# Moving two query projections, the output transposes and a trailing sum in a fused attention and pooling layer

**Profiler page.** The page is one execution under the profiler, slowest core; times in us unless marked ns, Lnnn a source line. Parts: engine busy times, 40 slices in busy tenths (PEclk is TensorE's granted clock), DMA queues, the critical chain, the costliest instruction groups (busy, mean ns, idle before and its releaser), DMA issues.

```text
span 1345.0 us, 25620 instructions; the slowest of 8 cores (1341.1 to 1345.0 us)
## 1 busy us (share of the span) xinstructions
PE 1278.8 (95%) x7817; PEld 671.3 (50%) x7968; DVE 776.1 (58%) x1432; ACT 787.1 (59%) x1569; POOL 168.1 (12%) x305
## 2 busy tenths in 40 slices
PE   4789999999998999999998999999999899999996
PEld 1444545546544454554644455464554445455463
DVE  0557656373386847456258666727437575654825
ACT  2245655657645475765864556575665456566493
POOL 3011110200203030020111102010020201101000
PEclk9899999999999999999999999999999999999999
DMA  9953334041241404223034232403304142330301
GB/s 159 224 130 79 87 64 103 5 121 42 28 138 26 135 7 105 60 55 112 1 64 102 64 103 48 118 2 94 72 5 122 41 108 58 77 89 1 126 2 63
DMA packets 28499, 102.17 MB, mean 76 GB/s; under 512 B 3536, under 2 KB 3664, under 8 KB 27600
## 3 DMA queue, kind: packets, MB, share of 16 engines
q1 hardware_dynamic: 22320, 77.64, 19.4%
q0 software_dynamic: 6048, 22.87, 11.7%
HBM read 89.82 MB, written 33.55 MB: 92 GB/s over the span
## 4 chain that ended last, share of the span: by engine, by line
PE 89%; DVE 3%; DMA 3%; issue 2%; ACT 1%; POOL 1%; DVEq 0%; ACTq 0%; POOLq 0%; SPq 0%
PE pb L340 37%; PE pb L502 17%; PE pb L427 9%; PE pb L467 8%; PE pb L465 7%; PE pb L370 5%; PE pb L364 2%; PE pb L360 2%; DMA w_in_bf<-w_in 1%; DMA Vaug<-w_ut 1%; ACT pT L583 1%; PE pb L484 1%; DVE on L786 1%; PE pb L331 1%; DVE qr L729 0%
## 5 line engine op out<-in xcount | busy, mean ns | idle before, releaser
L340 PE MATMUL pb<-xT,w_in_bf 128*128 128x512 bf16 x2370 | 554.7, 382 | 33.4 <-DMA xT<-x_tr 15.4
L340 PEld LDWEIGHTS pb<-xT,w_in_bf 128*128 128x128 bf16 x2432 | 235.2, 98 | 303.9 <-issue 38.4
L583 ACT ACTIVATE pT<-pb 128x512 bf16<-128x512 f32 (+1 forms) x576 | 316.2, 574 | 40.3 <-PE pb L467 13.7
L502 PE MATMUL pb<-w_out_bf,yT 128*128 128x512 bf16 x1007 | 223.1, 379 | 4.4 <-DVE yT L804 2.1
L427 PEld LDWEIGHTS pb<-Vaug,pT 128*128 128x128 bf16 x2176 | 166.8, 98 | 116.6 <-issue 14.4
L427 PE MATMUL pb<-Vaug,pT 128*128 128x129 bf16 x2176 | 218.1, 221 | 5.0 <-POOL pT L311 4.1
L467 PE MATMUL pb<-qr,kdup 128*128 128x512 bf16 (+3 forms) x640 | 215.3, 348 | 2.9
L784 DVE RECIPROCAL rs<-pb 128x2 f32<-128x2 f32 x128 | 21.7, 170 | 320.2 <-PE pb L427 309.1
L465 PE MATMUL pb<-qn,Kn 128*128 128x512 bf16 (+3 forms) x585 | 200.9, 344 | 0.0
L315 POOL TENSOR_SCALAR_AFFINE_SELECT pT<-pT 128x128 bf16<-128x128 bf16 x128 | 45.7, 358 | 998.5 <-ACT pT L583 998.5
L502 PEld LDWEIGHTS pb<-w_out_bf,yT 128*128 128x128 bf16 x1024 | 97.7, 97 | 120.7 <-issue 6.9
(11 more groups left out here) (93 smaller groups left out, 1147.8 us busy)
## 6 DMA issues: line engine op xcount, KB each, us to landing
xres<-x SPq DMA_DIRECT2D x64, 512.0 KB, 8.5
out<-xres SPq DMA_DIRECT2D x63, 512.0 KB, 2.7
xT<-x_tr POOLq DMA_DIRECT2D x32, 512.0 KB, 9.1
scrX<-positions SPq DMA_DIRECT2D x16, 256.0 KB, 9.5
w_in_bf<-w_in POOLq DMA_DIRECT2D x2, 1024.0 KB, 39.3
w_out_bf<-w_out POOLq DMA_DIRECT2D x1, 2048.0 KB, 70.1
Vaug<-w_ut SPq DMA_DIRECT2D x1, 2048.0 KB, 17.7
Kn<-w_uq SPq DMA_DIRECT2D x1, 1536.0 KB, 34.3
```

Of the source, the lines that this page charges most:

```text
L340: m = pe.matmul(banks[bank][:], lhsT=w_in_bf[:, ORDER[i], kc, :], rhs=xT[:, n % 2, kc, :], start=(kc == 0), stop=(kc == 7))
L502: m = pe.matmul(banks[RING[k]][:], lhsT=yT[:, c, tt * 128:(tt + 1) * 128], rhs=w_out_bf[:, c, half * 512:(half + 1) * 512], start=(c == 0) ...
L583: act.activation(out=pT[:, step % 4, c0:TG], in_=banks[s % 4][:, c0:TG], func=AF.Exp, scale=SCALE).then_inc(a_exp, 1)
```

**Starting point.**

| what | before |
|---|---|
| time, median of three | 1345.33 us |
| profiled execution, its own time | 1346.01 us |
| span of its slowest core | 1345.0 us |
| TensorE matmuls busy | 1278.8 us (95%) |
| VectorE busy | 776.1 us (58%) |
| ScalarE busy | 787.1 us (59%) |
| GpSimd busy | 168.1 us (12%) |
| share of TensorE in the chain that ended last | 89% |
| mean granted TensorE clock of that core | 0.993 |

**Reference program.**

```python
h = x @ w_in                                      # 1024 -> 2368 columns
x_q, x_kv, k_rope_raw, gate_a, u_pool, gate_b = jnp.split(h, splits, axis=-1)

# mixer A: 4 heads, head width 128 + 64 rotary, causal over 2048 tokens
q = (rms_norm(x_q, q_norm_g) @ w_uq).reshape(B, S, 4, 192)
kv = (rms_norm(x_kv, kv_norm_g) @ w_ukv).reshape(B, S, 4, 256)
s = (q_nope @ k_nope.T + rope(q_rope) @ rope(k_rope_raw).T) * 192 ** -0.5
y_a = (softmax(where(mask, s, neg)) @ v) * silu(gate_a)

# mixer B: 4 channel groups, trailing windows 2/4/8/16
pooled = (cs[hi] - cs[lo]) / cnt - u_pool         # trailing mean minus token
y_b = (pooled @ pool_w) * pool_scale * silu(gate_b)

mix = concatenate([y_a, y_b]) @ w_out
x = layer_norm(2 ** 0.25 * x + mix, ln_g, ln_b)
```

**Modification.** Five things move; the work itself stays the same. The query projections of heads 2 and 3 (`second` 12 and 13) leave `MIDDLE` and stand behind the third score step, in banks 7 and 6. Weighted values and scores wait for the queries of their own head instead of all. The transposes of the head outputs stand ahead of the sixth early projection instead of behind it, with bank 2 in place of bank 4 for the last. In short groups the last trailing sum (`window` of channel group 1) and its gates stand behind the four heads, the two first gates behind head 0 and head 1. VectorE no longer waits for its own product after each half head, and `rs` has a slot for each half.

```diff
 MIDDLE = ([(CHUNK, i) for i in range(6, 11)]
...
-             (SECOND, 8), (SECOND, 9), (CHUNK, 15), (SECOND, 10), (SECOND, 11), (CHUNK, 16),
-             (CHUNK, 17), (CHUNK, 18), (SECOND, 12), (SECOND, 13)])
+             (SECOND, 8), (SECOND, 9), (CHUNK, 15), (SECOND, 10), (CHUNK, 16),
+             (CHUNK, 17), (CHUNK, 18), (SECOND, 11)])
+LATE_BANK = {12: 7, 13: 6}
 RING = (6, 7, 3, 4, 5, 0, 1, 2)
-O_BANK = (3, 6, 7, 4)
+O_BANK = (3, 6, 7, 2)
...
-        rs = sb("rs", [128, 4, 2], F32)
+        rs = sb("rs", [128, 8, 2], F32)
...
                     if h < 2:
-                        pe.wait_ge(v_second, NB * n + NB)
+                        pe.wait_ge(v_second, NB * n + (Q_LEFT[10] if h == 0 else NB))
...
                         if s == 0:
 
-                            pe.wait_ge(v_second, NB * n + Q_LEFT[11])
+                            pe.wait_ge(v_second, NB * n + Q_LEFT[9])
                             pe.wait_ge(a_chunk, NA * n + act_no(17) + 1)
-                        elif s == 3:
-
-                            pe.wait_ge(v_second, NB * n + Q_LEFT[13])
+                        elif s == 2:
+                            pe.wait_ge(a_chunk, NA * n + act_no(18) + 1)
                         elif s >= 4:
                             pe.wait_ge(a_exp, STEP0[n] + s - 3)
+                        if i == 0 and h > 0:
+                            pe.wait_ge(v_second, NB * n + Q_LEFT[10 + h])
...
+                    if s == 2:
+                        pe.wait_ge(v_second, NB * n + Q_LEFT[8])
+                        second(n, 12, LATE_BANK[12])
+                        pe.wait_ge(v_second, NB * n + Q_LEFT[11])
+                        second(n, 13, LATE_BANK[13])
                     if s >= 3:
                         weighted_values(n, (s - 3) // nst, (s - 3) % nst)
...
-                if n + 1 < NG:
-                    early_chunk(n + 1, 5)
-
                 for tt in range(4):
                     pe.wait_ge(v_on, 8 * n + 7 + tt // 2)
-                    if tt == 3 and n + 1 < NG:
-                        pe.wait_ge(a_chunk, NA * (n + 1) + 5)
...
                     t.then_inc(p_oT, 1)
                 if n + 1 < NG:
+                    early_chunk(n + 1, 5)
                     ssq_q(n + 1)
...
                     if n + 1 < NG:
-                        if k == 4:
+                        if k == 3:
+                            pe.wait_ge(a_chunk, NA * (n + 1) + 5)
+                        elif k == 4:
                             pe.wait_ge(a_chunk, NA * (n + 1) + 6)
...
                     if k == 1 and n + 1 < NG:
+                        pe.wait_ge(v_yTa, 4 * n + 4)
                         ssq_kv(n + 1)
...
                 query(n, 2)
                 query(n, 3)
-                if tg == 0:
-                    n_win = window(n, 1, 3, n_win)
-                    pool_gate(n, 3, 1)
-                    pool_gate(n, 2, 2)
 
                 for h in range(4):
                     for half in range(2):
...
-                        ve.wait_ge(v_on, k)
-                    if tg > 0 and h == 0:
+                    if tg == 0:
+                        if h < 2:
+                            pool_gate(n, 3 - h, 1 + h)
+                        elif h == 3:
+                            n_win = window(n, 1, 3, n_win)
+                            pool_gate(n, 0, 3)
+                            pool_gate(n, 1, 4)
+                        continue
+                    if h == 0:
                         n_win = window(n, 0, 2, n_win)
-                    if tg > 0 and h == 1:
+                    if h == 1:
                         n_win = window(n, 1, 3, n_win)
                         pool_gate(n, 3, 1)
                         pool_gate(n, 2, 2)
 
-                    if h == (2 if tg > 0 else 3):
+                    if h == 2:
                         pool_gate(n, 0, 3)
                         pool_gate(n, 1, 4)
```

More of the change, by code:

```diff
@@ L63, in bank_of @@
 def bank_of(kind, i):
+    if kind == SECOND and i in LATE_BANK:
+        return LATE_BANK[i]
     return RING[MIDDLE.index((kind, i)) % 8]
@@ L783, in vector_program @@
                             ve.wait_ge(v_on, k - 8)
-                        ve.reciprocal(out=rs[:, h, :], in_=pv3[:, :, 128]).then_inc(v_rs, 1)
+                        ve.reciprocal(out=rs[:, 2 * h + half, :], in_=pv3[:, :, 128]).then_inc(v_rs, 1)
                         ve.wait_ge(v_rs, k)
                         ve.tensor_tensor(out=on[:, 2 * half:2 * half + 2, h * 128:(h + 1) * 128], in0=pv3[:, :, 0:128],
-                                         in1=rs[:, h, :].unsqueeze(2).to_broadcast([128, 2, 128]),
+                                         in1=rs[:, 2 * h + half, :].unsqueeze(2).to_broadcast([128, 2, 128]),
                                          op=ALU.mult).then_inc(v_on, 1)
-                        ve.wait_ge(v_on, k)
-                    if tg > 0 and h == 0:
+                    if tg == 0:
[7 more added lines that the diff above has]
+                    if h == 0:
                         n_win = window(n, 0, 2, n_win)
-                    if tg > 0 and h == 1:
+                    if h == 1:
                         n_win = window(n, 1, 3, n_win)
```

**Estimate beforehand.** TensorE, busy for 95% of the span, was taken to set the time. 7 us won less 5 us given back in short groups, 2 us in long groups and about 1 us of smaller waits: 5 us faster, 1340.0 us (1334.5 to 1345.5).

**After the run.** The kernel now needs 0.59% less time.

The changed kernel takes 1337.1 us (1336.7 to 1338.1 us), the kernel before 1345.3 us; the ratio is 0.9941 with a 95% interval of 0.9912 to 0.997. All times and ratios here are of executions in which no die's clock was lowered throughout. The first four experiments have only one to three such times each and no ratio; their readings rest on the lengths of single groups in the trace, which repeat to some hundredths of a microsecond.

The account below looks back on a forecast made before the run.

Parts of the forecast that it names:

- TensorE sets the time, and only its gaps can be won: Whole span: TensorE is busy for 95%, no matrix work goes away, and the change can only win back its few gaps.
- a gain of 1.8 us each ahead of the transposes: Four short groups: about 1 us from a shorter first wait plus about 0.8 us of mask latency, 7 us in all.
- the first wait before an early projection 1 us shorter: Short groups: TensorE's wait for head outputs, up to 2.1 us, shrinks by about 1 us as VectorE starts heads earlier.
- the second wait unchanged: Short groups: the wait of about 1 us directly behind the last weighted values of head 2 stays.
- 0.8 us of a mask's latency covered by the late query projections: Short groups: two query projections between the first scores cover the mask's latency, about 0.8 us a group.
- 1.2 us given back because the sum and its gates, now behind the heads, hold up the output projection: Short groups: output projection could start at about 751.6, TensorE is there at about 750.3; about 5 us lost in all.
- the forecast had 4.9 us: Short groups: trailing sum starts at 746.7; after correction, gates and two output products, the output projection starts at about 751.6.
- the sum had 0.6 in each: Each short group's net gain in the forecast: 1.8 us won ahead of the transposes, about 1.2 us given back.
- "some 2 us" from the transposes: Long groups: transposes ahead of the early projection cover the output products, some 2 us in all.
- 1 us of smaller waits: A last term of the forecast's sum: about 1 us won from smaller waits, not placed further.
- the 2 us that the forecast had for all short groups: The four short groups together: 7 us won ahead of the transposes less 5 us given back at the output projection.

Follow-up runs that it names:

- The first four experiments: Changed kernel with one part undone each: query projections put back (1340.4 and 1341.6 us), output transposes (1352.3 us), trailing sum (1337.7 us), VectorE's own wait (1354.4 us).

**Why the prediction had the direction right and its size in the wrong places.**

**The main cause of the outcome.** The change is 8 us faster (1345.3 to 1337.1 us) through two of its smaller parts: VectorE no longer waits for its own product after each half head, and the output transposes stand ahead of the sixth early projection. Added to the old kernel, these two alone gave 1334.9 us (ratio 0.9925, 0.9906 to 0.9945), with the same long groups as the complete change and short groups of 66.7 to 66.9 us in place of 67.5. Without its own wait VectorE starts half heads that are ready 0.62 us apart, with it 0.94 us.

**TensorE sets the time, and only its gaps can be won: right.** It is busy for 95 and 96% of the spans, and the group lengths changed by just such gaps.

**Short groups, a gain of 1.8 us each ahead of the transposes: nearly right in size, the reason off.** The forecast had the first wait before an early projection 1 us shorter, as VectorE starts the heads earlier and skips its own waits, the second wait unchanged, and 0.8 us of a mask's latency covered by the late query projections. The first wait fell from 1.76 to 1.02 us, the second stayed at 1.02 us, and the 0.84 us wait for a mask went: from the first scores to the transposes, n = 8 lost 1.64 us, 21.09 to 19.45 us (before with the sixth early projection in it, now with the two query projections, 1.73 us in either case). But the heads need not start earlier for this: the removed wait alone, with the sum still ahead of them, brought the first wait to the same 1.02 us.

**Short groups, 1.2 us given back because the sum and its gates, now behind the heads, hold up the output projection: right in kind, too small.** From the first transpose to the output projection the time went from 1.40 us, or 3.13 with the 1.73 us of the projection that moved there, to 4.66 us: 1.53 us more. From the start of the sum's scan to the output projection the forecast had 4.9 us, the trace 5.4; the correction of a sequence's first tokens, behind the scan, took 0.81 us for 0.31 before, as it now falls beside an addition of GpSimd. So n = 4 and 8 won 0.25 and 0.10 us and n = 12 0.53 us (against the cores with full clock before), where the sum had 0.6 in each. The moved sum earned nothing. With the removed wait and the transposes in place, short groups took 66.7 to 66.9 us with neither of the two larger moves, 68.09 us with the sum moved, 67.41 us with the query projections late, and 67.5 to 67.6 us with both: each of the two lengthens these groups by itself, and the late projections earn 0.50 to 0.57 us a group only once the sum stands behind the heads.

**Long groups, "some 2 us" from the transposes and 1 us of smaller waits: the step that failed.** They won 5.3 us, by two terms that were mis-sized. The transposes give 0.29 us in each of the eleven long groups that have a next group, 3.2 us: putting them back alone lengthened exactly these, to 74.18, 84.69 and 95.24 us. The mechanism is the one forecast, the cover of the output products. But the stall is there in all eleven, where the view of waits before (core 4) shows six stretches, 2.1 us in all: it counts idle time from the modelled end of the matmul ahead, which leaves 0.12 us of the stall below. Core 5, n = 9, row sum and output projection, before (first) and changed:

```profile
823.91 0.38 PE L397 MATMUL pb<-sq_bf,mats_bf 128*128 128x512 bf16 x1
...
824.41 1.89 PE L502 MATMUL pb<-w_out_bf,yT 128*128 128x512 bf16 x8
```

```profile
819.46 0.38 PE L400 MATMUL pb<-sq_bf,mats_bf 128*128 128x512 bf16 x1
...
819.68 1.67 PE L509 MATMUL pb<-w_out_bf,yT 128*128 128x512 bf16 x7
```

The output projection starts 0.50 us behind the row sum before, and 0.22 us with the change.

The removed wait of VectorE gives another 0.36 to 0.54 us in each group with tg = 1 and 0.48 us in the last, 2.2 us, and the forecast had looked for it in the short groups only. In the last group the second half of the transposes waited 0.33 us for the last half head, and no longer does. What the wait did with tg = 1 is in three timelines of n = 9, core 5 of the kernel before, GpSimd, VectorE and TensorE:

```profile
807.20 0.88 POOL L315 TENSOR_SCALAR_AFFINE_SELECT pT<-pT 128x128 bf16<-128x128 bf16 x1 [3.09 <-ACT pT L583]
```

```profile
806.70 1.28 DVE L674 TENSOR_TENSOR_SCAN pws<-ubuf,wlast 128x512 f32<-128x512 f32 x1 [0.31 <-DVE on L786]
```

```profile
808.22 0.39 PE L427 MATMUL pb<-Vaug,pT 128*128 128x129 bf16 x4 [0.24 <-POOL pT L315]
```

and in the changed kernel, core 5, in the same order:

```profile
803.11 0.29 POOL L318 TENSOR_SCALAR_AFFINE_SELECT pT<-pT 128x128 bf16<-128x128 bf16 x1 [3.09 <-ACT pT L591]
```

```profile
801.89 1.28 DVE L682 TENSOR_TENSOR_SCAN pws<-ubuf,wlast 128x512 f32<-128x512 f32 x1
```

```profile
803.73 0.39 PE L430 MATMUL pb<-Vaug,pT 128*128 128x129 bf16 x4
```

Before, the mask fell into the scan and took 0.88 us for 0.29, and the weighted values behind it waited. Without its own waits VectorE starts the scan earlier beside the attention steps, the scan ends (803.17) just as the mask comes (803.11), and the stall is gone. Putting the wait back alone brought it back (the mask at 0.88 us, the same 0.24 us stall, 74.25 us for 73.89), and removing it alone took it away (74.17 us, with the transposes' 0.29 us still to win).

**The clock was no term of the sum, and it made the total for the short groups look right.** Before, three of eight cores, the slowest among them, lost 1.68 us in n = 12 to half clock; in the changed kernel's trace no core has such a stretch between the start-up and the end of the last matmul. This is part of the gain of the slowest core (69.72 to 67.52 us in that group, where 68.05 is the length without it). So it is by luck that the short groups n = 4, 8 and 12 won 2.55 us on core 5, near the 2 us that the forecast had for all short groups: 0.9 us of it came from the terms that were forecast. With VectorE's wait removed alone, the first wait was 1.02 us and no core lost clock in n = 4, 8 or 12; with it put back alone into the changed kernel, the first wait was 2.1 us or more and every core did in at least one of them. What length of gap is needed is not shown.

About 1 us of the difference lies in the start-up ahead of the first scores, which varies by more than that between cores; whether the change has a part in it stays open.

**What to carry to other kernels.**

When several moves go in together, read the length of each repeated stage before and after, and try the smallest edits alone: here the removal of one self-wait and a swap of two steps gave the whole gain, and the two larger moves gave some 2 us of it back. Moving work of an engine to behind a critical step only helps if the next critical step does not wait for the same work. A view of waits can miss short stalls that recur in every stage; the distance between two starts shows them. A gap of TensorE has to be priced also by what it may do to the clock of the matmuls behind it.

**What the runs showed of the hardware.**

**The clock can fall to half in the middle of a busy kernel.** Before, n = 12, core 5: the early projection of eight matmuls behind a 1.77 us wait took 3.41 us in place of 1.89, and the view by windows shows the granted clock there at 0.50, the 1.2 GHz level:

```profile
1058.53 3.41 PE L340 MATMUL pb<-xT,w_in_bf 128*128 128x512 bf16 x8 [1.77 <-DVE on L786]
```

```profile
1059.20:1061.50 2.30, 2.30 (x7) 0.87 (x6) 0.00 (x0) 0.00 (x0) 0.00 (x0) 0.50 0.00 0
```

With the transposes alone put back behind the sixth projection, gaps of 0.59 and 1.86 us ahead of the output projection were followed by it in each of n = 4, 8 and 12 on all eight cores; with 0.59 and 0.91 us, in the changed kernel, on none. The Trainium skill, "TensorE: Matmul & The Clock Gate", Part 1, says that the clock is set by how busy TensorE has been recently, and its table has two states, at 1.2 and 2.4 GHz; the 0.50 and 1.00 of these stretches agree.

**VectorE and GpSimd slow each other.** The mask that fell into the scan took 0.88 us for 0.29. Two gates of VectorE took 0.84 us with no addition of GpSimd beside them (ahead of the heads, kernel before), 1.71 us beside one (changed kernel), and 2.67 us beside two in a row (transposes put back alone). The moved sum slowed GpSimd in turn: its additions took 1.74 and 1.69 us beside scan and gates, for 1.34 and 1.15 with the sum ahead of the heads. The Trainium skill, "SBUF — State Buffer", section "Who interferes with whom", says that a VectorE instruction with two SBUF inputs and a GpSimd instruction that reads SBUF contend for a port pair that is locked exclusively, and that issue order decides which of the two blocks. The scan and the gates read two SBUF operands, and the traces agree: the mask that began 0.50 us into the scan ended at 808.08 us, the scan at 807.98.
